# Delta heads: the transposed inverse updated by its own product instead of a transposition

## The diff under test

The transposed inverse is kept in `t_mix` and updated by a product of its own, `qt`, right behind `q` (operands swapped), into the bank that `turn` wrote; VectorE subtracts it (`t`). The fill pieces of `turn` go to `p` of levels 2 to 5, and one to `v_turned`; the number of pieces in a head's levels and around them stays the same.

```diff
-FILL |= {f"{x}{s}": 1 for x in ("p", "q", "turn") for s in range(1, LEVELS)}
-FILL["turn1"] = 0
+FILL |= {f"p{s}": 2 if 1 < s < LEVELS - 1 else 1 for s in range(1, LEVELS)}
+FILL |= {f"q{s}": 1 for s in range(1, LEVELS)} | {"v_turned": 1}
...
                         done(last, h, f"q{s}")
-                        filled(h, f"turn{s}")
                         if s == 1:
                             act(h, "vk")
-                        dve(h, f"n{s}")
                         for a in range(PAIRS):
-                            last = pe.transpose(tiles(B6)[:, a, :], n_mix[:, a, :], ident)
-                        done(last, h, f"turn{s}")
+                            last = mm(tiles(B6)[:, a, :], p_mix[:, a, :], y_mix[:, a, :])
+                        done(last, h, f"qt{s}")
...
+                def transposed_less(h, s):
+                    pe_(h, f"qt{s}")
+                    done(tt_(t_mix, t_mix, tiles(B6)[:, 0:PAIRS, :], ALU.subtract), h, f"t{s}")
+                    own(h, f"t{s}")
...
-                        turned = tiles(B6)[:, 0:PAIRS, :]
                         if s < LEVELS - 1:
                             done(tt_(x_mix, n_mix, which_mask(s + 1), ALU.mult), h, f"x{s + 1}")
-                            pe_(h, f"turn{s}")
-                            done(tt_(y_mix, turned, which_mask(s + 1), ALU.mult), h, f"y{s + 1}")
+                            transposed_less(h, s)
+                            done(tt_(y_mix, t_mix, which_mask(s + 1), ALU.mult), h, f"y{s + 1}")
                             beside(s, h + 1, h - 1)
                         else:
                             done(tt_(tt[:, PAIRS:CH, :], n_mix, wide_pair(causal), ALU.mult), h, "odd")
-                            pe_(h, f"turn{s}")
-                            done(tt_(tt[:, 0:PAIRS, :], turned, wide_pair(causal), ALU.mult), h, "even")
+                            transposed_less(h, s)
+                            done(tt_(tt[:, 0:PAIRS, :], t_mix, wide_pair(causal), ALU.mult), h, "even")
```

More of the change, by code:

```diff
@@ L293, in pe_core @@
     for s in range(1, LEVELS):
-        steps += (only(h - 1, "o_spread") if s == LEVELS - 1 else []) + only(h, f"p{s}") + beside(s) + only(h, f"q{s}", f"turn{s}")
+        steps += (only(h - 1, "o_spread") if s == LEVELS - 1 else []) + only(h, f"p{s}") + beside(s) + only(h, f"q{s}", f"qt{s}")
     return steps
@@ L333, in dve_core @@
         last = s == LEVELS - 1
-        steps += beside(s) + only(h, f"n{s}", "odd", "even") if last else only(h, f"c{s + 1}", f"n{s}", f"x{s + 1}", f"y{s + 1}") + beside(s)
+        steps += (beside(s) + only(h, f"n{s}", "odd", f"t{s}", "even") if last
+                  else only(h, f"c{s + 1}", f"n{s}", f"x{s + 1}", f"t{s}", f"y{s + 1}") + beside(s))
     return steps
```

## The program it belongs to

```python
m = jnp.einsum('nbhid,nbhjd->nbhij', kb, kc) * decay
m = jnp.where(idx[:, None] > idx[None, :], m, 0.0) + jnp.eye(CHUNK, dtype=m.dtype)
rhs = jnp.concatenate([vc * bc[..., None], kb * jnp.exp(G)[..., None]], axis=-1)
sol = lax.linalg.triangular_solve(m, rhs, left_side=True, lower=True,
                                  unit_diagonal=True)
```

## Where the time went without the edit

| what | value |
|---|---|
| median of 3 runs | 3116.39 us (3114.52 to 3120.6) |
| profiled execution's own time | 3124.22 us |
| its span | 3122.4 us |
| mean granted TensorE clock | 0.988 |
| PE / DVE / ACT / POOL busy | 3038.9 / 1483.1 / 720.4 / 1750.8 us |
| TensorE's share of the chain that ended last | 90% |

### One profiled run, no edit

How to read it: one execution, slowest core, us unless ns; L and a number is a source line. 1 busy time by engine, 2 the same in 40 slices (tenths; PEclk the granted TensorE clock), 3 DMA queues, 4 the chain that set the end, 5 groups by cost and what they waited for, 6 DMA issues and landing times.

```text
span 3122.4 us, 41645 instructions
## 1 busy us (share of the span) xinstructions
PE 3038.9 (97%) x15360; PEld 2541.4 (81%) x15360; DVE 1483.1 (47%) x2290; ACT 720.4 (23%) x1449; POOL 1750.8 (56%) x992
## 2 busy tenths in 40 slices
PE   8999999999999999999999999999989999999998
PEld 7888876777788979888888888767778888788887
DVE  3332369765546236332253323686665471453413
ACT  1110124422222423110021102244222123231102
POOL 6666663443356745666656665635334558366664
PEclk9999999999999999999999999999999999999999
DMA  4233321211122322222222232212111324123232
GB/s 157 94 100 101 105 88 48 75 61 54 50 93 88 125 71 88 94 101 99 97 95 95 94 107 93 95 48 75 61 55 56 100 81 135 61 89 100 94 101 68
DMA packets 81169, 272.69 MB, mean 87 GB/s; under 512 B 8448, under 2 KB 16928, under 8 KB 81040
## 3 DMA queue, kind: packets, MB, share of 16 engines
q1 hardware_dynamic: 75808, 264.27, 25.6%
q10 hardware_dynamic: 5088, 5.96, 0.6%
q0 software_dynamic: 144, 0.62, 0.0%
HBM read 268.70 MB, written 2.12 MB: 87 GB/s over the span
## 4 chain that ended last, share of the span: by engine, by line
PE 90%; DVE 7%; issue 1%; ACT 1%; DMA 0%; ACTq 0%; SPq 0%; DVEq 0%
PE acc L654 80%; PE aux L654 8%; DVE dc L1962 1%; PE aux L915 0%; PE aux L1152 0%; DVE lc L1962 0%; DVE xf L1872 0%; DVE xl L1788 0%; DVE gt L2066 0%; DVE xf L1869 0%; DVE xf L2070 0%; ACT tmp L1369 0%; DVE tmp L2212 0%; DVE ml L1788 0%; DMA xf<-in_xT 0%
## 5 line engine op out<-in xcount | busy, mean ns | idle before, releaser
L618 POOL TENSOR_TENSOR wl<-raw,wh 128x1024 fp32r<-128x1024 f32 x496 | 1216.1, 2453 | 83.9 <-ACT wh L1369 43.9
L621 POOL TENSOR_SCALAR wh<-raw 128x1024 fp32r<-128x1024 f32 x480 | 527.4, 1099 | 1252.8 <-PE acc L654 862.9
L654 PE MATMUL acc<-xh,wh 128*128 128x512 f32 (+1 forms) x2688 | 1031.4, 388 | 15.6 <-ACT xh L1369 12.9
L654 PE MATMUL acc<-xh,wl 128*128 128x512 f32 (+1 forms) x2688 | 993.1, 374 | 0.0
L654 PE MATMUL acc<-xl,wh 128*128 128x512 f32 (+1 forms) x2688 | 953.2, 373 | 0.0
L654 PEld LDWEIGHTS acc<-xh,wh 128*128 128x128 f32 x2688 | 518.5, 193 | 107.6 <-issue 23.0
L654 PEld LDWEIGHTS acc<-xh,wl 128*128 128x128 f32 x2688 | 518.7, 193 | 83.0 <-issue 5.7
L654 PEld LDWEIGHTS acc<-xl,wh 128*128 128x128 f32 x2688 | 491.9, 192 | 88.9
L1788 DVE TENSOR_TENSOR hl<-tmp,hh 128x512 f32 x88 | 237.9, 2704 | 81.6 <-ACT hh L1369 81.6
L654 PE MATMUL acc<-hl,wh 128*128 128x512 f32 (+1 forms) x704 | 264.5, 376 | 0.0
L654 PE MATMUL acc<-hh,wl 128*128 128x512 f32 (+1 forms) x704 | 264.5, 376 | 0.0
(11 more groups left out here) (305 smaller groups left out, 4022.9 us busy)
## 6 DMA issues: line engine op xcount, KB each, us to landing
raw<-in_stream SPq DMA_DIRECT2D x496, 512.0 KB, 3.3
xf<-in_xT SPq DMA_DIRECT2D x2, 1024.0 KB, 10.4
bias<-rel_scratch ACTq DMA_DIRECT2D x2, 1024.0 KB, 5.8
mraw<-in_memT ACTq DMA_DIRECT2D x2, 1024.0 KB, 5.7
out_xT<-xf SPq DMA_DIRECT2D x16, 128.0 KB, 1.7
gate_w<-in_gate_w ACTq DMA_DIRECT2D x2, 512.0 KB, 5.2
sc<-in_ba_w ACTq DMA_DIRECT2D x2, 256.0 KB, 5.4
mask_bits<-in_masks POOLq DMA_DIRECT2D x1, 416.0 KB, 6.9
```

The costliest lines, as they stand in the source:

```text
L618: pool.tensor_tensor(wl[:, s, :], raw[:, s, :], wh[:, s, :].bitcast(F32), ALU.subtract).then_inc(unit_split, 1)
L621: pool.tensor_scalar(wh[:, s, :], raw[:, s, :], 1.0, 0.0, ALU.mult, ALU.add).then_inc(hi_step, 1)
L654: return pe.matmul(out, w, x, start=start, stop=stop, skip_group_check=True)
```

## On the chip

The kernel now needs 0.7% more time.

| what | before | after |
|---|---|---|
| median | 3118.49 us (4 runs, 3114.52 to 3123.68) | 3141.2 us (4 runs, 3139.81 to 3143.77) |
| ratio, 95% interval | | 1.007, 1.0052 to 1.0088 |
| profiled execution's own time | 3124.22 us | 3139.95 us |
| its span | 3122.4 us | 3136.4 us |
| mean granted TensorE clock of it | 0.988 | 0.988 |

The account below looks back on a forecast made before the run. TensorE was taken to bound the kernel where the change acts (busy 248.26 of 265 us). Gains of 5.6 + 6 + 3 us against losses of 9 + 2.5 + 2 gave about 1 us gained: 3114 us, range 3101 to 3125.

Parts of the forecast that it names:

- The work on TensorE: In TensorE's stream, a product pair in place of a turned pair costs about 0.2 us more, times 48: 9 us lost.
- The waits: TensorE's waits ahead of the transposition, 18.4 us over 16 times: 5.6 us gained at the first level, 6 at larger ones.
- the first level's waits: Eight waits with no fill ahead, about 0.7 us each, vanish behind two fill pieces: 5.6 us gained.
- the larger ones: Six waits, 12.6 us or so, during VectorE's next-head convolution, move to the next level's first product; half kept, 6 us gained.
- The clock: Matmuls of 512 columns right after a long wait took 0.63 us, later 0.48 at slowest; shorter waits may return 3 us.
- The last level: It loses its fill between the two results, with four VectorE operations in a row: 0.3 us times eight, 2.5 us lost.
- the spreading: The spreading of the outputs, which waited 2.3 us for the keys twice a layer, loses the fill ahead: 2 us lost.
- The way to the other side: The large waits vanish wholly and TensorE's clock stays up: 10 us more gained, so 3103 us.

## Review

### Why the prediction was wrong

It said 3114 us, no change that counts, from a sum of gains (waits and clock) and losses (work) that nearly cancelled. The change made the kernel 22.7 us slower. The losses came about as forecast, somewhat larger; the gains did not come at all. That second point is the step that failed: the forecast had 14.6 us gained, 11.6 from waits of TensorE that would vanish or halve behind one more piece of fill and 3 from the clock, and it took for granted that VectorE would keep its pace. Measured in the two stretches where the change acts (in each layer, from the turning of the first head's systems to the mixer's output projection), TensorE was idle for 33.5 us before and 35.1 after. Two slips in the forecast's own sum are small beside this: 1.1 us off the median of 3116.39 is 3115.3, not 3114, and 10 us more gained from 3114 is 3104, not 3103.

**The work on TensorE (forecast 9 us lost; measured about 13).** This is the largest part of the loss, and a term that was set too small: about 0.2 us for each of 48 levels, where 0.27 was measured. In the timelines a turned pair held the stream for 0.14 us, `q` alone for 0.36, and `q` with `qt` for 0.81: 0.31 us more per level, 14.9 over 48 levels. Some of that returns, since fewer groups stand between the fills and the first matmul behind each group is slow (its successor starts 0.32 us later instead of 0.23). In the two stretches, with idle time and lost clock taken out, TensorE's work grew from 604.1 to 616.9 us, 12.8 us. Added to the kernel before by itself, unread, the product cost 15.4 us (3134.2 against 3118.84).

**The waits (forecast: 11.6 us gained, 4.5 lost; measured: 1.6 lost in all).** The forecast let the first level's waits of 0.7 us vanish behind two pieces of fill, and halved the larger ones of the next level. In the changed kernel they are 0.78 and 2.06 us, one step further on, and hardly shorter than the 0.7 and 2.3 us of before. The extra piece of fill was there, but VectorE came later. In the second head it scales the queries at the same time in both kernels; the masking of `x_mix` for the third level, for which the 2.06 us were waited, then ends at 720.02 us before and at 722.86 after. First the kernel before (columns: start, duration, engine and line):

```profile
707.63 0.68 DVE L2206 TENSOR_TENSOR dc<-dc,eg 128x512 f32<-128x512 f32 x1
...
719.60 0.42 DVE L2220 TENSOR_TENSOR tmp<-tmp,mask_bits 128x256 f32<-128x256 f32 x1
```

Then the changed kernel, with two of VectorE's operations on the way, the masking of `c_mix` (L2216) and that of `x_mix` (L2223), and GpSimd's splitting of a weight beside each:

```profile
707.61 0.68 DVE L2210 TENSOR_TENSOR dc<-dc,eg 128x512 f32<-128x512 f32 x1
...
711.63 2.62 DVE L2216 TENSOR_TENSOR tmp<-mt,mask_bits 128x256 f32<-128x256 f32 x1
...
720.73 2.13 DVE L2223 TENSOR_TENSOR tmp<-tmp,mask_bits 128x256 f32<-128x256 f32 x1
```

```profile
711.25 2.71 POOL L619 TENSOR_TENSOR wl<-raw,wh 128x1024 fp32r<-128x1024 f32 x1
...
720.18 2.40 POOL L619 TENSOR_TENSOR wl<-raw,wh 128x1024 fp32r<-128x1024 f32 x1
```

Both maskings start while GpSimd is running and end 0.29 and 0.28 us after it ends (713.96 and 714.25; 722.58 and 722.86); undisturbed they take 0.42 us. Added up between the scaling of the queries and this masking, VectorE's operations were held (took longer than undisturbed ones) for 5.4 us in the changed kernel and for 2.8 before, when it was mainly the next head's convolution; with one subtraction more (0.42 us) that makes up the 2.84 us, as an estimate from the durations in the two timelines. The maskings over the first layer's heads, and the subtractions, which have one operand in PSUM (minimum/median/maximum ns):

```profile
L2220 DVE TENSOR_TENSOR tmp<-tmp,aux x24: 405/418/422, 650.3 to 887.7; 128x256 f32<-128x256 f32 x24
L2184 DVE TENSOR_TENSOR tmp<-tmp,aux x24: 406/414/422, 651.1 to 888.4; 128x256 f32<-128x256 f32 x24
L2216 DVE TENSOR_TENSOR tmp<-mt,mask_bits x20: 410/424/2615, 647.8 to 881.2; 128x256 f32<-128x256 f32 x20
L2223 DVE TENSOR_TENSOR tmp<-tmp,mask_bits x20: 424/425/2149, 650.7 to 882.8; 128x256 f32<-128x256 f32 x20
L2225 DVE TENSOR_TENSOR tmp<-tmp,mask_bits x20: 424/425/2175, 651.5 to 885.3; 128x256 f32<-128x256 f32 x20
```

The two with a PSUM operand (L2220 and L2184) never exceed 0.422 us; the three that read two SBUF tiles took up to 2.6 us. Before, the masking to `y_mix` read the transposed matrix from PSUM, and none of these took longer than 0.425 us:

```profile
L2222 DVE TENSOR_TENSOR tmp<-aux,mask_bits x20: 410/422/425, 650.2 to 876.1; 128x256 f32<-128x256 f32 x20
```

The Trainium skill, page "SBUF — State Buffer", section "SBUF: two separate sides", describes this: a VectorE operation with two SBUF inputs and a GpSimd operation that reads SBUF share a port pair, which whoever starts first keeps for its whole instruction. The trace agrees, with the numbers just given. The forecast had no such term. The change moved `y` from a PSUM operand to two SBUF operands (L2225), and the level's maskings met GpSimd more often: over the whole kernel what the maskings to `c_mix`, `x_mix` and `y_mix` took beyond 0.425 us each summed to 23.9 us before and 53.4 us after, of which 5.9 are those of `y_mix`.

How much of the loss is owed to the holds no run separated, and they alone do not decide the time: they still summed to 47.5 us in the kernel without the subtraction (3127.65 us) and to 48.9 in the one with fill pieces moved to the waits (3123.84 us). What was shown is that VectorE's row sets the waits: without the subtraction (0.41 us a level) the same TensorE work took 3127.65 us, 13.5 less. And with a turning in place of the product, TensorE's work fell by 9.2 us in the two stretches but the time by only 1.3, for the most part since its idle time rose by 6.6.

**The clock (forecast 3 us gained; none gained, some 5 lost, not clear of the scatter).** The forecast expected shorter waits and so fewer falls. The waits did not shorten, and the clock's time at 1.2 GHz in the two stretches went from 23.9 to 41.0 us in the profiled pair. But over the whole of these two executions it was 77.1 and 78.8 us, and over all the runs the difference is smaller than in the stretches: mean granted clock 0.9897 in 16 runs of before, 0.9882 in 4 of after, which is 9.4 us more at the lower level, about 4.7 us lost; the four runs lie between 0.986 and 0.990, so the difference is not clear of their scatter. With pieces of fill moved to the waits, one more of them ahead of the third level's first product (its wait 0.78 us instead of 2.06), and the same operations, the time at the lower level in the stretches was 13.7 us and the kernel took 3123.84 us, 17.4 less than as changed.

**The last level and the spreading (forecast 2.5 and 2 us lost).** The four operations in a row at the last level cost almost nothing: in the second head the product behind them starts 0.33 us after the last fill matmul, against 0.23 from one fill matmul to the next, so 0.1 us (0.09 to 0.16 over the eight heads) where 0.3 was forecast. The spreading of the outputs lost the fill ahead of it and its wait for the next head's keys grew from 2.29 to 3.36 us, twice a layer, 4.3 us in all: the forecast had half of that.

**The way to the other side** had been named as the large waits vanishing, to 3103 us. The range's upper end, 3125 us, allowed for no case in which the gains fail altogether: with the forecast's own losses of 13.5 us and no gain the time would be 3129.9 us.

So the main cause: the second product adds about 13 us to a stream that is already full, and the waits that were to pay for it stayed (33.5 us idle before, 35.1 after) because VectorE reached the next level later too. Work, idle time and the clock's 4.7 us make 19.1 of the 22.7 us; the rest is not assigned, and the runs of one kernel scatter by more than that. Put by runs: with the fill pieces in their old places the changed kernel took 3133.57 us, 14.7 more than before, about as much as the product added alone (15.4), and the new places of the pieces cost the other 7.6. With pieces moved to where the waits are, most of the loss goes: 3123.84 us, a ratio of 1.0021 (1.0011 to 1.0031). The product's work is still there then (618.6 us in the stretches against 604.1 before); it is paid by 4.7 us less idle time than before and 10.2 us less at the lower clock.

### What to carry to other kernels

Swapping a cheap step that waits for one that costs more but waits less pays only if the wait goes, so follow the engine that releases it, here VectorE with one more operation a level, before counting the wait as won. Where fill work covers waits, its places belong to the chain that they were tuned for: after the chain has changed, read the waits again and move the pieces, which here was worth 17.4 us of 22.7. A gap of TensorE can also cost what the clock loses behind it: in the changed kernel's two stretches half of the time at the lower level was 20.5 us, beside 35.1 us of gaps.

### What the runs showed of the hardware

The scatter of the unchanged kernel follows its granted clock: of 16 runs the two at 0.987 took 3125.69 and 3122.58 us, the two at 0.992 took 3113.35 and 3112.71. The same waits do not always bring the clock down: the two layers of the profile before have the same idle time (16.7 and 16.8 us) and 17.1 against 6.8 us at the lower level. A wait of 0.78 us at the third level was not followed by a fall (fill pieces at the waits), one of 2.06 was (the changed kernel), and one of 1.64 was not (no subtraction); all three stand in the second head of the first layer.

A product pair of 128x128 in fp32 that follows another in the stream holds it for 0.45 us, behind fill for 0.36, and a turned pair for 0.14 us: a transposition costs a third of a product or a little more.
